# Gated-DeltaNet recurrence: sample group's norm, update and outputs, blockwise solve and small steps moved to other places of the program order

**Profile.** The page is one execution under the profiler, slowest core; times in us unless marked ns, Lnnn a source line. Parts: engine busy times, 40 slices in busy tenths (PEclk is TensorE's granted clock), DMA queues, the critical chain, the costliest instruction groups (busy, mean ns, idle before and its releaser), DMA issues. The chain is left out here.

```text
span 2395.0 us, 45306 instructions
## 1 busy us (share of the span) xinstructions
PE 2260.8 (94%) x17755; PEld 2175.7 (91%) x17755; DVE 1602.9 (67%) x3011; ACT 1067.7 (45%) x2180; POOL 1089.1 (45%) x841
## 2 busy tenths in 40 slices
PE   7999999799999999999998899898997988999998
PEld 6999999599999999999987888787896888999998
DVE  6786585978585687765854756757665347776585
ACT  4443344444343554433446455463552325443353
POOL 2765563066565636655642022130323543665562
PEclk9999999899999999999999999999998999999999
DMA  3233323013433312323223334525445251332322
GB/s 126 80 100 95 106 85 108 21 56 103 124 100 101 101 62 86 101 88 106 84 60 93 93 109 127 144 70 136 123 121 167 92 177 45 93 98 89 101 85 77
DMA packets 298701, 235.61 MB, mean 98 GB/s; under 512 B 45531, under 2 KB 288884, under 8 KB 298203
## 3 DMA queue, kind: packets, MB, share of 16 engines
q1 hardware_dynamic: 298491, 232.72, 32.1%
HBM read 207.22 MB, written 27.93 MB: 98 GB/s over the span
## 5 line engine op out<-in xcount | busy, mean ns | idle before, releaser
L895 POOL TENSOR_TENSOR w_l<-raw,w_h 128x512 fp32r<-128x512 f32 (+1 forms) x424 | 528.4, 1267 | 308.0 <-ACT w_h L1629 307.9
L895 POOL TENSOR_TENSOR w_l<-wsum,w_h 128x512 fp32r<-128x512 f32 x216 | 332.4, 1547 | 365.8 <-ACT w_h L1629 365.8
L1150 PE MATMUL acc<-hid,w_h 128*128 128x272 f32 x2432 | 463.0, 289 | 11.7 <-DVE y L2237 11.7
L1629 ACT ACTIVATE w_h<-raw 128x512 fp32r<-128x512 f32 (+1 forms) x576 | 323.4, 586 | 169.8 <-PE acc L1150 112.3
L1150 PEld LDWEIGHTS acc<-hid,w_h 128*128 128x128 f32 x2432 | 384.8, 189 | 13.2 <-issue 13.1
L1150 PE MATMUL acc<-hid,w_l 128*128 128x272 f32 x1216 | 350.7, 288 | 0.0
L2239 DVE TENSOR_TENSOR y<-acc,y 128x272 f32<-128x272 f32 x192 | 84.8, 442 | 253.7 <-PE acc L1150 230.9
L1629 ACT ACTIVATE w_h<-wsum 128x512 fp32r<-128x512 f32 x216 | 135.0, 625 | 260.0 <-DVE wsum L2174 244.1
L1150 PEld LDWEIGHTS acc<-hid,w_l 128*128 128x128 f32 x1216 | 230.2, 189 | 0.0
L1340 PE MATMUL acc<-hhi,dhi 128*128 128x272 f32 (+1 forms) x1040 | 199.1, 313 | 23.2 <-DVE dlo L2512 5.2
L2158 DVE TENSOR_TENSOR w_l<-raw,w_h 128x512 fp32r<-128x512 f32 x152 | 173.7, 1151 | 34.8 <-ACT w_h L1629 32.9
(11 more groups left out here) (343 smaller groups left out, 5948.9 us busy)
## 6 DMA issues: line engine op xcount, KB each, us to landing
raw<-in_w_ffn_gate_dram SPq DMA_DIRECT2D x44, 1024.0 KB, 5.3
raw<-in_w_ffn_up_dram SPq DMA_DIRECT2D x44, 1024.0 KB, 5.4
raw<-in_w_ffn_down_dram SPq DMA_DIRECT2D x48, 768.0 KB, 4.3
wraw<-in_dn_w_in_dram SPq DMA_DIRECT2D x48, 512.0 KB, 4.3
raw<-in_w_ffn_down_dram SPq DMA_DIRECT2D x16, 512.0 KB, 3.4
room<-in_state_delta_dram SPq DMA_DIRECT2D x16, 512.0 KB, 4.9
out_delta_sample_dram<-room SPq DMA_DIRECT2D x16, 512.0 KB, 5.2
wraw<-in_dn_w_out_dram SPq DMA_DIRECT2D x16, 512.0 KB, 3.8
```

Source lines behind the costliest of these rows:

```text
L895: pool.tensor_tensor(w_l[o % RING][:, 0:n, :], source(step, i), w_h[o % RING][:, 0:n, :].bitcast(F), ALU.subtract)\
L1150: last = pe.matmul(acc[m][:, hf, 0:HT], w[o % RING][:, k % HK4, :], hid[:, k, z, cols(hf)], start=(k == 0 and j == 0), stop=(k == step.til ...
L1629: act.activation(w_h[o % RING][:, 0:n, :], source(step, i), ACT.Copy).then_inc(op_hi, 1)
```

**Timings so far.**

| | us |
|---|---|
| median of 3 runs | 2396.44 (2395.0 to 2401.76) |
| the profiled execution's own time | 2397.07 |
| its span in the profile | 2395.0 |
| TensorE matmul busy | 2260.8 (94%) |
| VectorE busy | 1602.9 (67%) |
| ScalarE / GpSimd busy | 1067.7 / 1089.1 |

**Task.**

```python
lower = jnp.where(strict, einsum('bhnid,bhnjd->bhnij', kb, k) * decay, 0.0)
t_mat = lax.linalg.triangular_solve(eye + lower, eye, left_side=True, lower=True, unit_diagonal=True)
u = einsum('bhnij,bhnje->bhnie', t_mat, vb)
w = einsum('bhnij,bhnjd->bhnid', t_mat, kb * exp(gc)[..., None])
...
v_new = ui - einsum('bhcd,bhde->bhce', wi, state)
o = einsum(q * exp(g), state) + einsum(attn, v_new)
state = state * exp(g_last) + einsum('bhcd,bhce->bhde', k_dec, v_new)
...
o = rmsnorm(o, norm_w) * silu(z)
```

**Patch.** Only numbers in the list of places are altered; no operation is added or taken away. For groups 0 to 2 (not the last, `late`) the samples' outputs and norm go ahead of their state update, which follows at s+13 and s+15 in place of s+11 and s+15. For g > 0 the solve takes 12 places in place of 14 and ends at 44 in place of 46. The samples' decay starts one place later, the tails of the keys one later, one decay sum one earlier, and the first load of inverses one earlier.

```diff
-                        put(at + 6 + (g > 0 and kind == "q"), "tails", g, t // 2)
+                        put(at + 6 + (g > 0 and kind in "kq"), "tails", g, t // 2)
...
-                put(b - 2 - (c == 0), "inverse_in", g, c)
+                put(b - (2, 4)[c == 0], "inverse_in", g, c)
...
-                a = p0 + ((11, 17, 22, 25) if g else (9, 10, 16, 17))[c]
+                a = p0 + ((11, 17, 21, 25) if g else (9, 10, 16, 17))[c]
...
-                put(solve + j * (14 if g else 18) // (BLOCK - 1), "solve", g, j)
-            put(p0 + (46 if g else 44), "solve_end", g)
-            put(p0 + (46 if g else 44), "solved_out", g)
+                put(solve + j * (12 if g else 18) // (BLOCK - 1), "solve", g, j)
+            put(p0 + 44, "solve_end", g)
+            put(p0 + 44, "solved_out", g)
...
-            for at, step in ((25, "s_decay"), (26, "s_mask"), (27, "s_keys"), (27, "s_products"), (28, "s_unit"),
+            for at, step in ((26, "s_decay"), (27, "s_mask"), (27, "s_keys"), (27, "s_products"), (28, "s_unit"),
...
-            for at, step in zip(((6, 8, 10, 12, 14), (5, 6, 7, 8, 9))[late],
+            for at, step in zip(((6, 7, 9, 10, 12), (5, 6, 7, 8, 9))[late],
                                 ("s_right_side", "s_new_values", "s_outputs", "s_o_norm", "s_o_gate")):
...
-                put(s + 11 + 4 * half, "s_update", g, half)
+                put(s + (11 + 4 * half if late else 13 + 2 * half), "s_update", g, half)
```

**After the run.** Faster: a run takes 0.66% less time than it did.

| | before | after |
|---|---|---|
| median | 2399.1 us (4 runs, 2395.0 to 2401.79) | 2383.41 us (4 runs, 2380.61 to 2383.87) |
| ratio | 1 | 0.9934, 95% interval 0.9914 to 0.9953 |
| span of the profiled execution | 2395.0 us | 2381.8 us |
| TensorE matmul busy | 2260.8 us | 2259.5 us |

The account below looks back on a forecast made before the run. TensorE was taken to bound most of the recurrence, VectorE the end of each group. 9 us of waits and about 4 to 5 us of clock summed to about -14 us, giving 2383 us, range 2373 to 2393.

Parts of the forecast that it names:

- 9 us of waits: At three group boundaries, TensorE's stop at the samples' norm goes and part returns; each boundary gains 3.0 us, three gain 9.
- 4 to 5 us of clock: In the boundary stretches, shorter TensorE stops give back about 4 to 5 us of the 12 us lost to lower clock.
- 8.7 us (three times 2.9): At the update's second half, a wait of 5.9 - 5.1 + 2.1 = 2.9 us remains at each of three boundaries.
- The step that failed: At the samples' norm, the 17.6 us of stops go; part comes back only at the second half of the update.
- The other moves: Moves besides putting the norm ahead of the update touch waits of 1 to 3 us; nothing counted for them.
- VectorE would end the first half of the update 2.1 us later: At each boundary, the last two solve pairs and closing copy delay this half's end by about 2.1 us, an estimate.
- three places at 3.25 us for two: TensorE reaches the update's second half three places later, about 5.1 us, by 3.25 us for two places.
- The strongest way to the other side: At boundaries, the 12-place solve delays weight splits, stopping TensorE as long as the norm plus 2.1 us: about 2403 us; slower 0.07.
- The 12 us that it started from: In three boundary stretches of 20 us each, the mixed 2.4 and 1.2 GHz clock loses 2.2 + 4.6 + 5.4 us.

**Why the prediction was right, and where its reason fell short.**

**The cause.** The change gains because it does two things at once at each of three group boundaries: TensorE no longer stands for the bank of the samples' norm, and VectorE ends the next group's solve before it starts the samples' update, not after. The second sends the inverse through memory earlier, so that it is there when TensorE comes for it. Either alone is worth almost nothing, since the two waits lie one behind the other and the one that is left takes up the time:

| what stands at the boundaries | wait at the norm, us | wait for the inverse, us | ratio to before |
|---|---|---|---|
| before | 17.6 | 2.7 | 1 |
| norm out of the way by a free bank, nothing moved | none | 20.3 | 0.9984 |
| norm out of the way by moving the samples' steps | none | 17.2 | 0.9985 |
| solve ended ahead of the update, norm left behind it | 12.7 | 0.7 | 1.0002 |
| free bank, and the solve's end ahead of the update | none | 2.1 | 0.9924 |
| samples' steps and update moved, solve still over 14 places | none | 3.1 | 0.9933 |
| the change | none | 1.2 | 0.9934 |
| the change with the solve's end put back behind the update | none | 16.4 | 1.0003 |

All rows with one wait left lie within 0.2% of before; all with neither gain 0.66 to 0.76%. Each group loads its inverse in four parts, and only the first load has to wait for the end of the solve. TensorE waited for this first load 17.9, 17.2 and 14.6 us in the three rows that lost the gain to the inverse (20.3, 17.2 and 16.4 us in the table), and not at all in the three rows with the gain and in the one with the solve alone ended early; the 0.7 to 3.1 us there are for the second load.

**The number was right, in part by luck.** The forecast was 2383 us, the time is 2383.41 us. The forecast started from 2396.44 us, and its sum was 9 us of waits and 4 to 5 us of clock; measured against the 2399.1 us of the fuller set the gain is 15.7 us. Over the recurrence the trace shows 13.6 us less idle time of TensorE and 3.4 us less busy time for the same matmuls. Of the waits, the 17.6 us at the norm went as forecast, and 8.1 us came back where 8.7 us (three times 2.9) were forecast; but 5.7 us of these came at a wait that the forecast did not name, that for the samples' new values. And the gain held only because of a move that the forecast counted at nothing: with the end of the solve put back behind the update the kernel took 2399.7 us.

**The step that failed** is that the norm's stop goes and nothing comes back but a wait at the second half of the update. The stop did go, and the second half of the update did cost little (2.4 us in two of three boundaries; 2.9 us at each was forecast). But taken alone, with the norm in a free bank and every step at its place, this gave 0.16% and not the forecast 0.6%. The forecast looked for the next wait among the readers of the same banks and did not follow VectorE's other product, the inverse. That was to be read from the trace of before: the last pair of the solve stood right behind the update (1512.71 to 1516.92 us for the update, 1517.55 us for the last operation of the solve), the inverse's store was issued right after it, and the load behind the store. These are the first load at the first boundary, its time from issue to landing (the last number), and the matmuls that read the first load at the first and second boundary, all before:

```profile
1523.59 0.45 SPq L813 DMA_DIRECT2D room<-x_blocks  x1
...
room<-x_blocks SPq DMA_DIRECT2D x1, 256.0 KB, 3.8
...
1528.60 0.45 PE L1422 MATMUL aux<-room 128*32 128x32 f32 x16
...
1675.19 0.45 PE L1422 MATMUL aux<-room 128*32 128x32 f32 x16 [1.93 <-DMA room<-x_blocks]
```

At the first boundary the load landed at about 1527.4 us, 1.2 us before TensorE came for it; at the second TensorE waited 1.9 us. So, with a 5.9 us stop at the norm just ahead, the inverse had 1.2 us of slack at one boundary and none at the next (some 3.7 us at the third), and a TensorE that comes 5.9 us earlier has to wait for it.

**"The other moves touch waits of 1 to 3 us and I count nothing for them."** This is the same failure from the other side. Where update and solve stood among each other was the second half of the cause. The solve over 12 places is not needed for it: with the samples' steps and the update moved and the solve still over 14 places the kernel took 2383.04 us. The other moves (decay, tails, one decay sum) were not tried by themselves; together with the denser solve they change no more than the intervals of these two times can show (0.9913 to 0.9953 against 0.9914 to 0.9953).

**That VectorE would end the first half of the update 2.1 us later**, with two solve pairs and a copy more ahead of it, was not what ruled. At the first boundary it began this half at 1520.06 us, after 2.91 us in which it stood idle for TensorE's matmul (1.44 us at the second boundary); so it was not busy without a break up to there. The two halves now stand two places apart, 3.25 us of TensorE's work by the forecast's own row, and the first takes VectorE 4.2 us: that leaves about 1.0 us, and the wait was 1.2 us at two boundaries. (The forecast's sum also has a slip: three places at 3.25 us for two are 4.9 us and not 5.1, which makes 3.1 us of its 2.9.) The wait for the new values, 8.3 us in place of 2.6, came on top: they stand behind a weight split on VectorE (1507.78 us for the split, 1508.91 us for the new values). That they were asked for one place earlier does not do this by itself: with the samples' steps moved and the solve still over 14 places the wait was 2.8 us, and 3.7 us with the update moved too.

**The strongest way to the other side** was that the solve over 12 places would delay the weight splits. With the solve alone in 12 places this happened: waits for splits grew from 2.6 to 8.6 us between 1380 and 1980 us, 2.8 us at the worst, and there was no gain. In the change they are 0.3 us in that stretch (a 2.6 us wait for a split lies ahead of it in both kernels), with the norm and the update out of the way.

**The clock.** The forecast had 4 to 5 us from shorter stops; 3.4 us of busy time came back. The 12 us that it started from were counted over three whole stretches of 20 us, also where TensorE stood still (7.0, 4.6 and 10.4 us of them), and a stop of half the length brought the lower level too at two of the three boundaries. Behind the 2.75 us wait for the new values in the kernel after, four projection matmuls take 1.11 us, where four took 0.66 us just ahead of it:

```profile
1505.89 0.66 PE L1340 MATMUL acc<-hlo,dhi 128*128 128x272 f32 x4
1509.31 0.80 PE L1542 MATMUL aux<-spare,cst 128*128 128x128 f32 x2 [2.75 <-DVE room L2701]
...
1512.14 1.11 PE L1340 MATMUL acc<-hlo,dhi 128*128 128x272 f32 x4
```

Read in steps of 1 us, the granted clock stood at the lower level (0.50, which is 1.2 GHz) for about 7, 10 and 17 us at the three boundaries before, and for about 7, 3 and 7 us after. Ahead of its fall in the kernel after, TensorE had stood 2.75 us at the first boundary and 2.77 us at the second, both times for the new values. At the third boundary the same stop of 2.77 us left the clock at 2.4 GHz; it fell about 13 us later, among four waits of 0.9 to 1.6 us for GpSimd (L1026).

**What to carry to other kernels.**

Before counting a wait as gain, list what the waiting engine needs next and when each of these things will be there if it comes earlier; here a 17.6 us wait was worth 0.16% until a second producer behind the same operation was moved as well. On an engine that runs in order, put what has the longest way to its reader (here a trip through memory of some 10 us) ahead of what is read close by (the update, 4.2 us). Test such a pair with all four combinations: each part alone, both, and the full change with one part taken back.

**What the runs showed of the hardware.**

The way from VectorE to TensorE through memory took 10.8 us at the first boundary, from the issue of the first store at 1522.91 us to the matmul at 1533.69 us (the kernel before with only the norm's bank changed). Of this 5.8 us pass before the load is issued, behind eight stores of 64 KB and two other transfers on one queue. At the same place it took 9.7 us where one transfer fewer stood ahead of the load (the kernel after with the solve's end put back), and 12.1 us at the second boundary of the former run. The store lands 2.6 us and the load of 256 KB 3.8 us after its issue (medians at the first boundary of the kernel before; the load of its second boundary took 5.5 us). The Trainium skill ("DMA: Bandwidth & Descriptors", Anatomy of one DMA) gives, for DMAs issued from GpSimd, about 2.0 us plus the bytes at 436 GB/s; carried over to these, which SyncE issues, that is an estimate of 2.15 and 2.6 us. The trace shows more, 2.6 and 3.8 us, and the measurement decides.

One operation of the solve took 1.92 us in place of some 0.33 us at each of the three boundaries of the kernel after (1.94 us in the kernel before), where GpSimd had begun a 1.93 us operation 0.2 us ahead of it. VectorE at the first boundary of the kernel after:

```profile
1509.18 0.32 DVE L2621 TENSOR_TENSOR stat<-room,stat 64x175 f32<-64x175 f32 x1
1509.53 1.92 DVE L2624 TENSOR_TENSOR stat<-stat 64x175 f32<-64x175 f32 x1
```

and GpSimd at the same time:

```profile
1509.33 1.93 POOL L1010 TENSOR_TENSOR room<-room,cst 128x1024 f32<-128x1024 f32 x1 [28.21 <-DVE room L2701]
```

Both end within 0.2 us of each other. The Trainium skill ("SBUF — State Buffer", SBUF: two separate sides) says that a VectorE operation with two inputs in SBUF and a GpSimd operation that reads SBUF exclude each other on a shared port for a whole instruction, and that the one that starts first gets it. The trace agrees, with 1.6 us lost on VectorE's busiest stretch. What moving that GpSimd operation would bring was not tried.
